# A mixture-of-experts block: the down projection in three fp32r products

**Trace summary.** How to read it: one execution, slowest core, us unless ns; L and a number is a source line. 1 busy time by engine, 2 the same in 40 slices (tenths; PEclk the granted TensorE clock), 3 DMA queues, 4 the chain that set the end, 5 groups by cost and what they waited for, 6 DMA issues and landing times.

```text
span 2059.3 us, 32459 instructions
## 1 busy us (share of the span) xinstructions
PE 1994.1 (97%) x7915; PEld 1190.6 (58%) x7916; DVE 1190.1 (58%) x2065; ACT 680.6 (33%) x1144; POOL 390.6 (19%) x478
## 2 busy tenths in 40 slices
PE   7999999999999999998989999999999999999998
PEld 3444446774444444454456666666666666666665
DVE  3117799884540111256356677866666677678764
ACT  4002215551022000121034445543444454455542
POOL 4000002120000000011012333333333333332232
PEclk9999999999999999999999999999999999999999
DMA  7111002000103000314138889997888889889983
GB/s 220 41 41 41 0 31 67 0 0 5 56 31 123 31 31 27 129 54 184 64 151 261 268 265 320 365 306 236 250 256 259 258 284 313 268 277 377 335 270 49
DMA packets 82478, 337.04 MB, mean 164 GB/s; under 512 B 11521, under 2 KB 28033, under 8 KB 57345
## 3 DMA queue, kind: packets, MB, share of 16 engines
q1 hardware_dynamic: 52272, 243.76, 30.5%
q0 software_dynamic: 27712, 83.78, 18.6%
q10 hardware_dynamic: 2448, 8.91, 1.1%
HBM read 294.21 MB, written 57.15 MB: 171 GB/s over the span
## 4 chain that ended last, share of the span: by engine, by line
PE 95%; issue 2%; DVE 1%; ACT 1%; DMA 1%; SPq 0%; ACTq 0%; DVEq 0%
PE ps L388 25%; PE ps L899 16%; PE ps L405 16%; PE ps L805 5%; PE ps L928 5%; PE ps L831 5%; PE ps L375 4%; PE ps L329 3%; PE ps L346 3%; PE ps L817 3%; PE ps L917 2%; PE ps L991 1%; PE ps L339 1%; PE ps L395 1%; PE ps L365 1%
## 5 line engine op out<-in xcount | busy, mean ns | idle before, releaser
L405 PE MATMUL ps<-main,bias_t 128*128 x736 | 335.6, 599 | 14.4 <-issue 14.1
L899 PE MATMUL ps<-main,wring 128*128 128x512 f32 x768 | 330.4, 592 | 0.6 <-DVE main L530 0.6
L388 PE MATMUL ps<-w_hi,x_hi 128*128 (+1 forms) x752 | 303.2, 403 | 5.9 <-issue 5.9
L433 DVE TENSOR_TENSOR w_lo<-main,w_hi (+1 forms) x256 | 296.4, 1219 | 5.3 <-ACT w_hi L427 5.3
L388 PE MATMUL ps<-w_hi,x_lo 128*128 (+1 forms) x752 | 294.8, 392 | 0.0
L388 PE MATMUL ps<-w_lo,x_hi 128*128 (+1 forms) x752 | 294.2, 391 | 0.0
L427 ACT ACTIVATE w_hi<-main (+1 forms) x256 | 256.9, 1060 | 19.7 <-SPq L269 19.1
L899 PEld LDWEIGHTS ps<-main,wring 128*128 128x128 f32 x768 | 145.8, 190 | 184.0 <-issue 183.2
L770 POOL DMA_INDIRECT out<-wring,bias_t x92 | 159.6, 1735 | 390.3 <-DVE wring L1405 225.8
L405 PEld LDWEIGHTS ps<-main,bias_t 128*128 128x128 f32 x736 | 132.4, 190 | 156.8 <-issue 156.8
L595 DVE TENSOR_TENSOR x_lo<-ps,x_hi 128x512 fp32r<-128x512 f32 x188 | 121.1, 686 | 75.0 <-ACT x_hi L456 75.0
(11 more groups left out here) (173 smaller groups left out, 2276.5 us busy)
## 6 DMA issues: line engine op xcount, KB each, us to landing
main<-w_gate SPq DMA_DIRECT2D x64, 1024.0 KB, 6.9
main<-w_up SPq DMA_DIRECT2D x64, 1024.0 KB, 9.4
main<-w_down SPq DMA_DIRECT2D x64, 1024.0 KB, 10.5
wring<-w_in SPq DMA_DIRECT2D x12, 1024.0 KB, 5.7
main<-x SPq DMA_DIRECT2D x16, 512.0 KB, 6.0
wring<-w_in SPq DMA_DIRECT2D x3, 2048.0 KB, 8.2
out<-main ACTq DMA_DIRECT2D x9, 512.0 KB, 2.6
main<-w_o SPq DMA_DIRECT2D x1, 4096.0 KB, 16.0
```

Source lines behind the costliest of these rows:

```text
L388: mm = pe.matmul(ps[2 + par][:, :], xp[:, cols], gu_cols(wp, e, k), start=(k == 0 and i == 0), stop=(k == KD - 1 and i == 2))
L405: mm = pe.matmul(ps[4 + n][:, :], hsT2[par][:, P * k:P * k + P], dn_cols(e, k, n), start=(k == 0), stop=(k == KF - 1))
L433: dve.tensor_tensor(w_lo[:, bass.ds((e % 2) * GU + j * PIECE, PIECE)], raw_gu[:, bass.ds((e % NGU) * GU + j * PIECE, PIECE)], w_hi[:, bass ...
L899: mm = pe.matmul(ps[2 * (it % 2) + b][:, :], gchunk(slot, part, m)[:, k, :], src[:, k, 512 * n:512 * n + 512], start=(k == 0), stop=(k == ...
```

**Starting point.**

| What | Before |
|---|---|
| median of 3 runs | 2063.89 us (2061.08 to 2069.92) |
| span of the profiled execution | 2059.3 us |
| TensorE busy | 1994.1 us, 97% |
| VectorE busy | 1190.1 us, 58% |
| ScalarE busy | 680.6 us, 33% |
| GpSimd busy | 390.6 us, 19% |
| down projection (L405), 736 records | 335.6 us busy |
| gate and up products (L388), 3 x 752 records | 303.2 + 294.8 + 294.2 us busy |
| low parts of gate and up weights (L433), 256 pieces | 296.4 us busy |
| high parts of gate and up weights (L427), 256 pieces | 256.9 us busy |
| indirect scatter (L770), 92 issues | 159.6 us busy |
| moved by DMA | 337.04 MB |

**Task.**

```python
N_EXPERTS, TOP_K, D_EXPERT, DISPATCH_BLOCK = 64, 8, 256, 128
# each token chooses 8 of 64 experts; its slots are sorted by expert,
# and each expert's slots are padded to whole blocks of 128
def expert_block(args):
    tok, w, e = args
    xb = h_pad[tok]                                   # 128 x 1024
    y = (jax.nn.silu(xb @ w_gate[e]) * (xb @ w_up[e])) @ w_down[e]
    return y * w[:, None].astype(y.dtype)
routed = jax.ops.segment_sum(yb.reshape(n_slots, d), slot_tok, num_segments=n + 1)[:n]
return (routed + shared).reshape(b, s, d)
```

**Change tried.** The down projection of the experts becomes three fp32r products: h and w_down are each split into a high part (a copy rounded to fp32r, by ScalarE) and a low part (the difference, by VectorE). The raw w_down has one buffer in place of four, and its split pair has two. The weight splits are made when an expert's first block is two ahead: gate and up of the next expert, w_down of this one. ScalarE copies both halves of the output. Empty slots lie out of bounds and are dropped in the scatter, and the 128 spare output rows are gone. SyncE waits for the w_down before it issues the gate and up loads of the next expert.

```diff
-        raw_dn = main[:, NGU * GU:NGU * GU + NDN * DN]
-        PARTS = NGU * GU + NDN * DN
+        raw_dn = main[:, NGU * GU:NGU * GU + DN]
+        PARTS = NGU * GU + DN
         w_lo = nc.alloc_sbuf_tensor_at("w_lo", [P, 2 * GU], F32R, offset=main_at + 4 * PARTS)
         w_hi = nc.alloc_sbuf_tensor_at("w_hi", [P, 2 * GU], F32R, offset=main_at + 4 * (PARTS + 2 * GU))
+        d_lo = nc.alloc_sbuf_tensor_at("d_lo", [P, 2 * DN], F32R, offset=main_at + 4 * (PARTS + 4 * GU))
+        d_hi = nc.alloc_sbuf_tensor_at("d_hi", [P, 2 * DN], F32R, offset=main_at + 4 * (PARTS + 4 * GU + 2 * DN))
...
         def down(pe, b, par, e):
-            pe.wait_ge(s["dn_here"], e + 1)
-            pe.wait_ge(s["hsT_ev"], b + 2)
-            pe.wait_ge(s["y_evA"], b + 1)
-            pe.wait_ge(s["y_evD"], b + 1)
+            pe.wait_ge(s["d_hi_ready"], DPIECES * e + DPIECES)
+            pe.wait_ge(s["d_lo_ready"], DPIECES * e + DPIECES)
+            pe.wait_ge(s["hT_hi"], b + 1)
+            pe.wait_ge(s["hT_lo"], b + 1)
+            if not (isinstance(b, int) and b == 0):
+                pe.wait_ge(s["y_ev"], 2 * b)
             for n in range(2):
                 for k in range(KF):
-                    mm = pe.matmul(ps[4 + n][:, :], hsT2[par][:, P * k:P * k + P], dn_cols(e, k, n), start=(k == 0), stop=(k == KF - 1))
+                    cols = slice(F * par + P * k, F * par + P * k + P)
+                    for i, (hp, dp) in enumerate(((hsT_hi, d_hi), (hsT_hi, d_lo), (hsT_lo, d_hi))):
+                        mm = pe.matmul(ps[4 + n][:, :], hp[:, cols], dn_cols(dp, e, k, n), start=(k == 0 and i == 0), stop=(k == KF - 1 and i == 2))
             mm.then_inc(s["y_done"], 1)
 
         def gu_cols(w, e, k):
             return w[:, bass.ds((e % 2) * GU + k * F, KD * F + F)].rearrange("p (a f) -> p a f", f=F)[:, ::KD, :]
 
-        def dn_cols(e, k, n):
-            return raw_dn[:, bass.ds((e % NDN) * DN + (k * D + 512 * n), 512)]
-
-        def first_block(eng, b, e, e_before, split, pieces):
-
-            if isinstance(b, int) and b == 0:
-                split(eng, b, e, pieces)
-            else:
-                with eng.If(e > e_before):
-                    split(eng, b, e, pieces)
-
-        def split_hi(act, b, e, pieces):
+        def dn_cols(d, e, k, n):
+            return d[:, bass.ds((e % 2) * DN + (k * D + 512 * n), 512)]
...
+        def split_hi(act, e):
             act.wait_ge(s["gu_here"], e + 1)
-            if not (isinstance(b, int) and b == 0):
-                act.wait_ge(s["gu_done"], b)
-            for j in pieces:
+            for j in range(PIECES):
                 act.activation(w_hi[:, bass.ds((e % 2) * GU + j * PIECE, PIECE)], raw_gu[:, bass.ds((e % NGU) * GU + j * PIECE, PIECE)],
                                ACT.Copy).then_inc(s["w_hi_ready"], 1)
 
-        def split_lo(dve, b, e, pieces):
-            for j in pieces:
+        def split_lo(dve, e):
+            for j in range(PIECES):
                 dve.wait_ge(s["w_hi_ready"], PIECES * e + (1 + j))
                 dve.tensor_tensor(w_lo[:, bass.ds((e % 2) * GU + j * PIECE, PIECE)], raw_gu[:, bass.ds((e % NGU) * GU + j * PIECE, PIECE)],
                                   w_hi[:, bass.ds((e % 2) * GU + j * PIECE, PIECE)], ALU.subtract).then_inc(s["w_lo_ready"], 1)
+
+        def down_hi(act, e):
+            act.wait_ge(s["dn_here"], e + 1)
+            for j in range(DPIECES):
+                act.activation(d_hi[:, bass.ds((e % 2) * DN + j * DPIECE, DPIECE)], raw_dn[:, DPIECE * j:DPIECE * (j + 1)], ACT.Copy
+                               ).then_inc(s["d_hi_ready"], 1)
+
+        def down_lo(dve, e):
+            for j in range(DPIECES):
+                dve.wait_ge(s["d_hi_ready"], DPIECES * e + (1 + j))
+                dve.tensor_tensor(d_lo[:, bass.ds((e % 2) * DN + j * DPIECE, DPIECE)], raw_dn[:, DPIECE * j:DPIECE * (j + 1)],
+                                  d_hi[:, bass.ds((e % 2) * DN + j * DPIECE, DPIECE)], ALU.subtract).then_inc(s["d_lo_ready"], 1)
...
         def copy_hT(act, b, par):
             act.wait_ge(s["hsT_done"], b + 2)
-            act.activation(hsT2[par], ps[7][:, 0:F], ACT.Copy).then_inc(s["hsT_ev"], 1)
+            if not (isinstance(b, int) and b < 2):
+                act.wait_ge(s["y_done"], b - 1)
+            act.activation(hsT_hi[:, F * par:F * par + F], ps[7][:, 0:F], ACT.Copy).then_inc(s["hT_hi"], 1)
...
-            dve.tensor_scalar(idx_i[:, 8 + u:9 + u], slot_w2[:, 0, u:u + 1], BIG, cst[:, C_EMPTY:C_EMPTY + 1], ALU.add, ALU.min
-                              ).then_inc(s["idx_step"], 1)
...
+        def low_hT(dve, b, par):
+            dve.wait_ge(s["hT_hi"], b + 1)
+            dve.tensor_tensor(hsT_lo[:, F * par:F * par + F], ps[7][:, 0:F], hsT_hi[:, F * par:F * par + F], ALU.subtract).then_inc(s["hT_lo"], 1)
...
+            def next_weights(e, par):
                 sp.wait_ge(s["w_lo_ready"], PIECES * e - PIECES)
-                load_gu(sp, e, e % 2)
-                gu_in(sp, e, e % 2)
-            with sp.Fori(0, EXP // NDN - 1) as q:
-                for j in range(NDN):
-                    e = q * NDN + (NDN + j)
-                    sp.wait_ge(s["w_lo_ready"], PIECES * e - PIECES)
-                    load_gu(sp, e, j % 2)
-                    last = sp.value_load(end_i[0:1, bass.ds(q * NDN + j, 1)], min_val=0, max_val=MAXBLK)
-                    sp.wait_ge(s["y_done"], last)
-                    load_dn(sp, e, j)
-                    gu_in(sp, e, j % 2)
-                    dn_in(sp, q + (2 if j else 1), (j - 1) % NDN)
-            dn_in(sp, EXP // NDN, NDN - 1)
+                load_gu(sp, e, par)
+                sp.wait_ge(s["d_lo_ready"], DPIECES * e - DPIECES)
+                load_dn(sp, e - 1)
+                gu_in(sp, e, par)
+                sp.wait_ge(s["dl"], 16 * e)
+                sp.sem_inc(s["dn_here"], 1)
+
+            with sp.Fori(0, EXP // 2 - 1) as q:
+                for j in range(2):
+                    next_weights(q * 2 + (2 + j), j)
+            sp.sem_inc(s["gu_here"], 1)
+            sp.wait_ge(s["d_lo_ready"], DPIECES * (EXP - 1))
+            load_dn(sp, EXP - 1)
...
-                pool.tensor_copy(named, idx_i[:, 8 + u:9 + u]).then_inc(s["to_ready"], 1)
+                pool.tensor_copy(named, idx_i[:, u:u + 1]).then_inc(s["to_ready"], 1)
...
-                                        y_sb[u % 2], None, bounds_check=last_row, oob_is_err=True, compute_op=ALU.add
+                                        y_sb[u % 2], None, bounds_check=last_token, oob_is_err=False, compute_op=ALU.add
...
             def body(b, u):
                 silu_act(act, b + 1, (u + 1) % 2)
-                e, e_before = expert_of(act, b + 3), expert_of(act, b + 2)
+                e, e_before = expert_of(act, b + 2), expert_of(act, b + 1)
                 copy_xT_act(act, b + 2, u % 2)
-                first_block(act, b + 3, e, e_before, split_hi, (0, 1))
+                with act.If(e > e_before):
+                    split_hi(act, e + 1)
                 act.wait_ge(s["y_done"], b + 1)
                 if not (isinstance(b, int) and b < 2):
                     act.wait_ge(s["y_out"], 16 * b - 16)
-                act.activation(y_sb[u % 2][:, 0:512], ps[4][:, :], ACT.Copy).then_inc(s["y_evA"], 1)
+                for n in range(2):
+                    act.activation(y_sb[u % 2][:, 512 * n:512 * n + 512], ps[4 + n][:, :], ACT.Copy).then_inc(s["y_ev"], 1)
                 copy_hT(act, b + 1, (u + 1) % 2)
-                first_block(act, b + 3, e, e_before, split_hi, (2, 3))
+                with act.If(e > e_before):
+                    down_hi(act, e)
...
             def body(b, u):
+                low_hT(dve, b, u % 2)
                 weigh(dve, b + 1, (u + 1) % 4)
                 slot_rows(dve, b + 4, u)
                 copy_xT_dve(dve, b + 2, u % 2)
                 one_hot(dve, b + 5, (u + 1) % 2)
-                e, e_before = expert_of(dve, b + 3), expert_of(dve, b + 2)
-                dve.wait_ge(s["y_done"], b + 1)
-                if not (isinstance(b, int) and b < 2):
-                    dve.wait_ge(s["y_out"], 16 * b - 16)
-                dve.tensor_copy(y_sb[u % 2][:, 512:1024], ps[5][:, :]).then_inc(s["y_evD"], 1)
-                first_block(dve, b + 3, e, e_before, split_lo, range(PIECES))
+                e, e_before = expert_of(dve, b + 2), expert_of(dve, b + 1)
+                with dve.If(e > e_before):
+                    split_lo(dve, e + 1)
+                    down_lo(dve, e)
```

More of the change, by code:

```diff
@@ L40 @@
 PIECE = GU // PIECES
+DPIECES = 2
+DPIECE = DN // DPIECES
 MAXBLK = T * TOP_K // P + EXP
 NGU = 2
-NDN = 4
 ROUTE_SCALE = 2.5
@@ L56 @@
 AX = mybir.AxisListType.X
-C_ID, C_TRI, C_ONE, C_IOTA, C_MASK, C_ROW, C_EPS, C_PID, C_EMPTY, C_BASE = 0, 128, 256, 384, 512, 576, 584, 585, 586, 587
+C_ID, C_TRI, C_ONE, C_IOTA, C_MASK, C_ROW, C_EPS, C_PID, C_BASE = 0, 128, 256, 384, 512, 576, 584, 585, 586
 C_END = C_BASE + MAXBLK + 8
@@ L137, in build @@
```

(112 more changed lines are left out.)

**Forecast.** TensorE was taken to bound the expert stage before the change; its 83 us saving alone would give 1981 us. With VectorE's split work counted, 35 us less remained, minus 15 us for late weights: 2044 us, between 2012 and 2085.

**Effect.** The edit cost 4.3% of the run time.

The kernel takes 2156.9 us after the change (2146.64 to 2167.05, four runs) against 2066.58 us before: ratio 1.0429, 95% interval 1.04 to 1.0459. It is 90 us slower, where 20 us less were forecast. The span of the profiled execution goes from 2059.3 to 2144.8 us.

The account below looks back on a forecast made before the run.

Parts of the forecast that it names:

- TensorE bounds the stage, and three fp32r products are cheaper than one fp32 product: Expert down projection: twelve fp32r multiplications take 2.8 us against 3.69 us for four fp32, saving 83 us in 92 blocks.
- A block with a split costs VectorE 11.2 us: VectorE, block in which an expert is split: 4.3 us remaining work, 4.62 us gate and up, 2.3 us w_down.
- An expert with two blocks costs two TensorE blocks and 0.5 us of delay, 19.5 us: Expert stage: the 28 experts not limited to one block take 19.5 us each, 546 us together.
- 15 us for late weights: Weight loads: 15 us given back, as one w_down buffer is left and gate and up loads queue behind its landing.
- The strongest way to the other side: Single-block experts: w_down lands late, ScalarE and VectorE wait in order, 1.5 us more for each of 36, about 2098 us.

Follow-up runs that it names:

- all three: Kernel after the change, with low part of h earlier, gate and up loads earlier, low parts of w_down left out: 2034.41 us, 0.9827 of the kernel before.

**Why the prediction was wrong.**

**The main cause.** The change makes VectorE compute the low part of h for the down projection, and puts this 0.41 us operation behind the weight splits of the previous block: 4.63 us for gate and up, and 2.35 us for w_down, which the change adds. VectorE works in order, so TensorE waited 112.4 us in 51 blocks for it, up to 3.9 us at once, and after such waits its clock was at times halved, which cost another 49 us in the down projections. With this operation moved ahead of the w_down splits alone, the kernel took 2113.87 us in place of 2156.9. Together with gate and up loads issued earlier it took 2077.31 us: two changes of order return 79.6 of the 90 us lost, and the down projection's wait falls to 5.4 us.

**What the order cost was mostly the clock.** VectorE needs 11.2 us in a block with a split and TensorE 9.6 us undisturbed, so part of the waiting stays wherever the operation stands. With the operation moved alone, TensorE's waits in the stage fell only from 117.2 to 104.1 us, half of them now ahead of the gate and up products; the down projections fell from 310.8 to 277.0 us. With the loads earlier too, the down projections came to 262.9 us, 47.9 us less, of the 67.5 us by which the span of the profiled execution shrank. The waits that were left, 67.3 us for the low part of the rows that gate and up read, were at most 1.5 us long. That shorter waits kept the clock up fits this, but the place of the waits changed with their length, and no run separates the two.

**TensorE bounds the stage, and three fp32r products are cheaper than one fp32 product: right, the size somewhat over.** The forecast was 0.9 us a block and 83 us in all. Measured from start to next start, less waits, it is 3.48 us before and 2.86 us with both orders mended, 0.63 us a block, 58 us in 92 blocks (320.6 to 262.9 us). The 3.69 us that were used hold the modelled end of the last product, which overlaps the next instruction, while the 2.8 us for the new form came from starts alone: the two were not read in the same way. The Trainium skill (FP8 and Floating Point Precision, "TensorE Precision Notes") counts four passes for true fp32. The trace is in line with it: a fp32 multiplication took 0.87 us (a quarter of 3.48), 3.7 times the 0.24 us of a fp32r product of the same shape (a twelfth of 2.86).

**A block with a split costs VectorE 11.2 us: right.** From split to split of two successive blocks it is 11.20 us (1500.18 to 1511.38), and the w_down split took 2.35 us where 2.3 were forecast.

**An expert with two blocks costs two TensorE blocks and 0.5 us of delay, 19.5 us: wrong, and this step sank the forecast.** From the weight split of one expert to that of the next, VectorE's timeline gives 22.6 us on average for an expert with two blocks: 3.1 us more than forecast, 84 us over 27 of them. VectorE's work in a split block was added up as if TensorE needed only its sum; but TensorE needs one particular result, and that one came last. In one such expert two successive distances from down projection to down projection, 11.18 and 12.29 us, make 23.5 us. From the weighting of h to the end of the low part of h VectorE took 12.1 us (1495.36 to 1507.41), of which 1.07 us went in waits for ScalarE, and TensorE stood 2.44 us where 0.5 were allowed. In the other block, which had no split, the clock had fallen: 11.18 us in place of 9.6. Its down projection at 1484.34, after a wait of 2.25 us, took 4.1 us to the next instruction in place of 2.87. The forecast had no term for the clock at all. With the operation moved, an expert with two blocks takes 21.1 us; with the loads earlier instead, still 22.7; with both, 20.8.

**15 us for late weights: the place was wrong and the size too small.** The forecast feared w_down, but ScalarE waited only 2.4 us for it. It waited 77.6 us for gate and up weights, since SyncE waits for w_down to land before it issues their load, in one stretch 7.4 us after that of w_down. This struck the experts with one block: from split to split they took 12.0 us on average where 11.2 were forecast, 29 us over 35 of them. With the low part of h moved alone they took 12.4 us; with the load issued right behind w_down they took 11.6 us and the kernel 2131.43 us, 25.5 us less; on top of the moved operation the same edit gave 36.6 us (2113.87 to 2077.31). It is the second cause, not the first: TensorE's wait for the low part of h stayed at 104.1 us under it.

**The strongest way to the other side, 2098 us, was a late w_down: the wrong mechanism, and short of the measured time.** The waits for w_down itself were 2.4 us in all; the gate and up loads held back behind its landing were worth 25 to 37 us, as shown above.

**What remains is VectorE's load.** With the low part of h moved and the loads earlier, the kernel is still 0.5% slower than before; with the low parts of w_down left out as well it took 2034.41 us, ratio 0.9827. So TensorE's gain is real, and the low parts of w_down on VectorE (43 us in that setting) eat it. That ScalarE now copies both halves of the output, that experts are split two blocks ahead in place of three, and that empty slots are dropped (GpSimd's queue moved 69.13 MB in place of 83.78), was not tried by itself; what each is worth stays open.

**What to carry to other kernels.**

When work moves from a bound engine to one with spare time, do not compare sums: find the operation on the second engine that the first one waits for, and add up what stands ahead of it in program order in the fullest block. Put such a short operation ahead of bulk work whose consumer is a block away. Look at the granted clock as well as at the waits: here most of what the better order returned was clock, while the sum of the waits hardly fell. When a ring of buffers is cut to one, read the issuing engine's order too: a wait for one landing delays every load behind it.

**What the hardware showed unexpectedly.**

Waits of about 2 to 4 us cost TensorE more than their length. Across the kernels, with its wait for the low part of h, the mean length of a down projection and the granted clock of the profiled span:

| Kernel | wait, us | longest, us | down, us a block | clock |
|---|---|---|---|---|
| after the change | 112.4 | 3.9 | 3.38 | 0.969 |
| earlier loads | 104.1 | 2.9 | 3.27 | 0.973 |
| low parts of w_down left out | 68.7 | 6.0 | 3.05 | 0.982 |
| low part of h earlier | 40.3 | 4.5 | 3.01 | 0.985 |
| low part of h and loads earlier | 5.4 | 1.5 | 2.86 | 0.993 |
| all three | 4.0 | 0.9 | 2.85 | 0.992 |

With 67.3 us of waits spread over 63 blocks, none over 1.5 us (low part of h and loads earlier), no down projection ran longer than 3.07 us; with 112.4 us in waits of up to 3.9 us the clock fell again and again. In the kernel after the change 32 down projections ran longer than 3 us, each behind a wait of 1.8 us or more. Not each long wait did it: 11 others, behind waits of 1.9 to 2.6 us, ran at full speed, such as the one at 1507.81, which waited 2.44 us. The Trainium skill (TensorE: Matmul & The Clock Gate, Part 1) has the same two levels, 1.2 and 2.4 GHz, and says that activity releases the throttle. The trace agrees: products are 0.43 and 0.23 us apart at the two levels, and after the down projection at 1484.34 the clock rose again while the products ran on without a gap.
